# Conv state by single-element transfers to and from the layout by channel, in place of transposes on TensorE

## What was changed

The state is read by 16 transfers, one for each row, straight into `stT` by channel: element (j, p) of a row goes to partition p, block j. `stT` now lies in the part of `raw0` behind the 1,024 columns that sections A to F use, and the transfers are issued by ScalarE's queue near the start. The new state is written by 10 such transfers from `cs`, issued by ScalarE's queue between F and G. The transposes, their evictions and the row buffers are gone. In both directions a piece of a transfer is one element of 4 bytes.

```diff
--- before.py
+++ after.py
@@ -33,8 +33,8 @@
            F=(64, 72, 74), G=(108, 116, 118), H=(124, 132, 126))
 SIZE = dict(A=1024, V=1024, B=1024, C=1024, D=1024, E=1024, F=1024, G=WMAX, H=1280)
 
-M_B, M_C, M_F, M_G = 3, 19, 35, 36
-L_C, L_F, L_S, L_H, L_Y = 8, 16, 18, 24, 26
+M_B, M_C, M_G = 3, 19, 35
+L_C, L_F, L_H, L_Y = 8, 16, 18, 20
 MERGES = LV + 1
 
 
@@ -108,6 +108,8 @@
     raw = [r(f"raw{i}", [128, WMAX]) for i in range(2)]
     whi = [r(f"whi{i}", [128, WMAX], fr) for i in range(2)]
     wlo = [r(f"wlo{i}", [128, WMAX], fr) for i in range(2)]
+
+    stT = at("stT", [128, FC, 16], 1024 * 4)
     r = Region(33792, 49152)
     NCST = consts.shape[1]
     CST0 = r.at
@@ -223,9 +225,6 @@
     gg = r("gg", [128, TT])
     part = r("part", [128, FC, NS])
     cs = at("cs", [128, FC, 10], H0 + 16640)
-    stT = at("stT", [128, FC, 16], A0 + 40000)
-    strow = at("strow", [16, FF], A0 + 48000)
-    csr = at("csr", [10, FF], F0)
 
     r = Region((CST0 + 4 * offs["cos"] + 31) // 32 * 32, CST0 + 4 * NCST + 4 * LV * 64)
     pxh = r("pxh", [128, 2, TT], fr)
@@ -431,11 +430,6 @@
             for it in range(2):
                 for k in range(4):
                     load("H", k, it, [wpg_v[:, :, it * 4 + k, :], wpl_v[:, :, it * 4 + k, :]])
-                if it == 0:
-                    for b in range(2):
-                        sp.wait_ge(lv_free[b], L_H // 2)
-                    sp.dma_start(conv_prompt[0, 0], csr[0:2, :]).then_inc(stored, 16)
-                    sp.dma_start(conv_sample[0, :, 1, :], csr[2:10, :]).then_inc(stored, 16)
             yp = y_prompt[0].rearrange("(i p) n -> p i n", p=128)
 
             for i in range(5):
@@ -448,7 +442,7 @@
             sp.wait_ge(xt_stored, 16)
             sp.wait_ge(ss_stored, 80)
             sp.wait_ge(rsm_stored, 80)
-            sp.wait_ge(stored, 16 * 11)
+            sp.wait_ge(stored, 16 * 19)
 
 
         @block.tensor
@@ -728,12 +722,6 @@
                               start=True, stop=True).then_inc(lv_full, 1)
 
 
-            pe.wait_ge(st_loaded, 16)
-            wait_misc(M_F, 0, 0, 0)
-            for j in range(FC):
-                mm = pe.transpose(mb[:, j * 16:(j + 1) * 16], strow[:, j * 128:(j + 1) * 128],
-                                  ident[0:16, 0:16])
-            mm.then_inc(misc_full, 1)
             product("F", 0, 0, 0, 0, C8, 0, xbh, xbl, chunk_wait=lambda c: pe.wait_ge(xb_lo, c + 1))
             mean_square(0)
             for k in range(1, 4):
@@ -748,22 +736,9 @@
                 product("G", k, it, k % 2, k // 2, range(11 * (k % 2), 11 * (k % 2) + 11), 0, ach, acl,
                         first=k % 2 == 0, last=k % 2 == 1, tper=2)
 
-            def conv_rows(n):
-
-                pe.wait_ge(lv_free[n % 2], L_S // 2 + n // 2)
-                for j in range(4 * n, min(4 * n + 4, FC)):
-                    mm = pe.transpose(lvb[0:10, n % 2, (j % 4) * 128:(j % 4 + 1) * 128], cs[:, j, :], ident)
-                mm.then_inc(lv_full, 1)
-
-            with pe.Fori(0, 3) as it:
+            with pe.Fori(0, 4) as it:
                 for k in range(4):
                     half_sum(k, it)
-            pe.wait_ge(cs_ready, FC)
-            for k in range(4):
-                half_sum(k, 3)
-                if k < 3:
-                    conv_rows(2 * k)
-                    conv_rows(2 * k + 1)
 
             def wait_bank(n):
 
@@ -870,6 +845,10 @@
             hi("A", 1, 0)
             act.wait_ge(vec_ready, 1)
             act.activation(lbt[:, 1:3, :], lbt[:, 1:3, :], ACT.Exp).then_inc(lb_exp, 1)
+            for row in range(2 * NS):
+
+                act.dma_start(stT[:, :, row], state_conv[0, row // 2, row % 2].rearrange("(j p) -> p j", p=128),
+                              allow_slow_non_contiguous=True).then_inc(st_loaded, 16)
 
             act.sem_inc(v_taken, 1)
             for it in range(2):
@@ -1053,8 +1032,6 @@
                            ACT.Copy).then_inc(p_hi, 1)
 
 
-            act.dma_start(strow[:], state_conv[0].rearrange("b w n -> (b w) n")).then_inc(st_loaded, 16)
-
             def residual(sec, tile, it, per, gain):
 
                 j = it * per + tile
@@ -1075,8 +1052,6 @@
                     ahead("E", k, it)
                     residual("E", k, it, 4, 16)
 
-            act.wait_ge(misc_full, M_F + 1)
-            act.activation(stT[:].rearrange("p a b -> p (a b)"), mb[:, 0:FC * 16], ACT.Copy).then_inc(misc_free, 1)
             inverse_rms(0)
 
             def ffn(it, nxt=None):
@@ -1100,17 +1075,21 @@
             with act.Fori(0, 10) as it:
                 ffn(it)
             ffn(10, "G")
+
+            act.wait_ge(cs_ready, FC)
+            for w in range(2):
+                act.dma_start(conv_prompt[0, 0, w].rearrange("(j p) -> p j", p=128), cs[:, :, w],
+                              allow_slow_non_contiguous=True).then_inc(stored, 16)
+            for b in range(NS):
+                act.dma_start(conv_sample[0, b, 1].rearrange("(j p) -> p j", p=128), cs[:, :, 2 + b],
+                              allow_slow_non_contiguous=True).then_inc(stored, 16)
+
             def down(it, nxt=None):
                 for k in range(4):
                     done("G", k, it)
                     ahead("G", k, it, nxt)
                     if k % 2:
                         residual("G", k // 2, it, 2, 24)
-                    if nxt and k < 3:
-                        w = min(512, FF - 2 * k * 512)
-                        act.wait_ge(lv_full, L_S + 2 * k + 1)
-                        act.activation(csr[:, 2 * k * 512:2 * k * 512 + w], lvb[0:10, 0, 0:w],
-                                       ACT.Copy).then_inc(lv_free[0], 1)
 
             with act.Fori(0, 3) as it:
                 down(it)
@@ -1452,7 +1431,7 @@
                 step(dve.reciprocal(rstd[:], rstd[:]))
 
 
-            dve.wait_ge(misc_free, M_F + 1)
+            dve.wait_ge(st_loaded, 32 * NS)
             old = stT[:].rearrange("p j (b w) -> p j b w", w=2)
 
             def tap(i):
@@ -1503,11 +1482,6 @@
                     ahead("G", k, it, nxt)
                     if k % 2:
                         low()
-                    if nxt and k < 3:
-                        n = 2 * k + 1
-                        w = min(512, FF - n * 512)
-                        dve.wait_ge(lv_full, L_S + n + 1)
-                        dve.tensor_copy(csr[:, n * 512:n * 512 + w], lvb[0:10, 1, 0:w]).then_inc(lv_free[1], 1)
 
             with dve.Fori(0, 3) as it:
                 down(it)
```

## The computation

```python
def _layer(h, p, s_hg0, s_ret0, conv0, ...):
    ...                                   # mixer: HGRN2 branch, retention branch, output projection
    xn = _rmsnorm(h, g_ffn)
    a, g = jnp.split(xn @ w_up, 2, axis=-1)                   # (tokens, 2816) each
    padded = jnp.concatenate([conv0.astype(a.dtype), a], axis=1)
    ac = conv_b + sum(padded[:, j:j + l, :] * conv_w[j] for j in range(CONV_W))
    conv_new = padded[:, -(CONV_W - 1):, :]
    h = h + (jax.nn.gelu(ac) * g) @ w_down
    ...                                   # per-layer embedding with its gate
    return h, s_hg, s_ret, conv_new
```

## Baseline

| | |
|---|---|
| time, median of 3 runs | 937.84 us (936.68 to 938.04) |
| the profiled execution's own time | 936.62 us |
| its span | 934.8 us |
| TensorE matmul busy | 911.3 us (97%) |
| VectorE busy | 523.9 us (56%) |
| ScalarE busy | 388.7 us (42%) |
| GpSimd busy | 236.0 us (25%) |
| DMA, mean over the span | 101 GB/s |
| granted TensorE clock, mean | 0.995 |

### One profiled run, no edit

One profiled execution on the slowest core, in us unless ns is written; L12 is line 12 of the kernel. 1 busy time (PEld: TensorE's weight loads), 2 busy tenths in 40 slices (PEclk: granted clock), 3 DMA queues, 4 the chain that ended last, 5 costly groups with the idle time before them and its releaser, 6 DMA issues. The chain is left out here.

```text
span 934.8 us, 20997 instructions
## 1 busy us (share of the span) xinstructions
PE 911.3 (97%) x7950; PEld 896.8 (96%) x7950; DVE 523.9 (56%) x613; ACT 388.7 (42%) x518; POOL 236.0 (25%) x289
## 2 busy tenths in 40 slices
PE   6999999999999999999999999999999999999996
PEld 5999988999999999999999999999999999999995
DVE  6432267777655655566566655555556433435653
ACT  7323356446345544323344444444443322213433
POOL 0006076777211010002631111111111021212341
PEclk9999999999999999999999999999999999999998
DMA  6333533233254434633323333333333333332212
GB/s 223 93 91 90 180 92 80 79 90 79 79 137 112 127 97 135 199 117 99 90 68 91 90 90 90 91 90 94 94 94 105 102 93 93 93 90 70 81 54 91
DMA packets 176471, 94.72 MB, mean 101 GB/s; under 512 B 17888, under 2 KB 174960, under 8 KB 176016
## 3 DMA queue, kind: packets, MB, share of 16 engines
q1 hardware_dynamic: 149698, 80.61, 29.0%
q10 hardware_dynamic: 26736, 13.60, 5.5%
HBM read 86.25 MB, written 8.03 MB: 101 GB/s over the span
## 5 line engine op out<-in xcount | busy, mean ns | idle before, releaser
L832 ACT ACTIVATE whi<-raw 128x1024 fp32r<-128x1024 f32 (+2 forms) x132 | 146.9, 1113 | 351.0 <-PE acc L486 350.2
L1169 DVE TENSOR_TENSOR wlo<-raw,whi 128x1024 fp32r<-128x1024 f32 (+2 forms) x132 | 195.7, 1482 | 172.3 <-ACT whi L832 172.3
L486 PE MATMUL acc<-xah,whi 128*128 128x260 f32 x896 | 186.9, 290 | 0.0
L486 PE MATMUL acc<-xah,wlo 128*128 128x260 f32 x896 | 180.2, 283 | 0.0
L486 PE MATMUL acc<-xal,whi 128*128 128x260 f32 x896 | 179.7, 282 | 0.0
L486 PE MATMUL acc<-xbh,whi 128*128 128x260 f32 x816 | 165.3, 284 | 0.8 <-issue 0.8
L486 PE MATMUL acc<-xbh,wlo 128*128 128x260 f32 x816 | 164.4, 283 | 0.0
L486 PE MATMUL acc<-xbl,whi 128*128 128x260 f32 x816 | 164.2, 283 | 0.0
L486 PEld LDWEIGHTS acc<-xah,whi 128*128 128x128 f32 x896 | 137.9, 189 | 3.3 <-issue 1.9
L486 PEld LDWEIGHTS acc<-xal,whi 128*128 128x128 f32 x896 | 137.9, 188 | 0.0
L486 PEld LDWEIGHTS acc<-xah,wlo 128*128 128x128 f32 x896 | 137.8, 188 | 0.0
(11 more groups left out here) (287 smaller groups left out, 1183.4 us busy)
## 6 DMA issues: line engine op xcount, KB each, us to landing
raw<-in_w_in SPq DMA_DIRECT2D x96, 256.0 KB, 3.1
raw<-in_w_up SPq DMA_DIRECT2D x88, 256.0 KB, 3.1
raw<-in_w_down SPq DMA_DIRECT2D x16, 384.0 KB, 3.3
raw<-in_w_down SPq DMA_DIRECT2D x16, 320.0 KB, 3.7
raw<-in_w_out SPq DMA_DIRECT2D x16, 256.0 KB, 3.0
raw<-in_w_ple_gate SPq DMA_DIRECT2D x8, 512.0 KB, 3.8
x_transposed<-xstg SPq DMA_DIRECT2D x1, 2080.0 KB, 7.5
hT<-x_transposed ACTq DMA_DIRECT2D x1, 2080.0 KB, 7.9
```

Source lines behind the costliest of these rows:

```text
L486: mm = pe.matmul(sums[:, b, 0:HT], wt[slot][:, w], xx[:, c, b * HT:(b + 1) * HT], start=first and i == 0 and q == 0, stop=last and i == n ...
L832: act.activation(whi[k % 2][:, 0:n], raw[k % 2][:, 0:n], ACT.Copy).then_inc(hi_ready, 1)
L1169: dve.tensor_tensor(wlo[k % 2][:, 0:n], raw[k % 2][:, 0:n], whi[k % 2][:, 0:n].bitcast(fp), SUB).then_inc(lo_ready, 1)
```

## A guess before measuring

TensorE was taken to bound the kernel nearly everywhere. A gain of 3.5 us would give 934.3 us; a loss of 52 us, taken from up to 120, made it 986 us, slower, range 933.5 to 1090 us.

## Timing with the edit

New time over old: 1.0945, so slower.

The kernel became slower: 1024.53 us median of 4 runs (1021.94 to 1032.77) against 937.27 us (936.68 to 938.04), ratio 1.0945, 95% interval 1.0916 to 1.0974, or 87 us. The profiled execution took 1032.77 us, the longest of the four, with a span of 1031.0 us; by spans the difference is 96.2 us.

A forecast was written before the change was run, and what follows sets the result against it.

The forecast's parts named there:

- TensorE bounds the kernel, and what keeps ScalarE from converting weights puts time on it: At the changed stretches TensorE has no gap, busy 911.3 of 934.8 us overall, so delays to ScalarE's weight conversions can add time.
- Its lead of two tiles: At the loads and at the stores, TensorE, two weight tiles ahead, can cover only some 10 us of ScalarE's hold each.
- The gain of the transposes taken away: Removing 22 transposes of the old state, some 1.3 us, and 22 for the new, about 2.2 us, gains 3.5 us.
- The sixteen loads, said to need 87 us: Just after the start, 16 loads at about 5.4 us each hold ScalarE if its queue accepts only as it drains.
- The ten stores, said to need 54 us: Before the down projection, 10 stores at the loads' price, about 5.4 us each, hold ScalarE if its queue accepts only as it drains.
- The halving of the largest loss, 120 us, to 52: For loads and stores together, less than half of the loss of up to 120 us was taken: 52 us before the gain.
- elements may be quicker than packets: On ScalarE's queue, single elements may move faster than packets of 512 bytes; a reason for taking 52 us, no size of its own.
- the queue may hold several: ScalarE's queue may hold several transfers at once; a reason for taking 52 us, no size of its own.
- The other side, 934.3 us with all issues taken in at 0.4 us each: All 26 issues, 6.4 and 4 us, hide in ScalarE's waits per tile; chance of faster by over 0.2%: 0.28.

## Looking back

### Why the prediction was right in outcome, and which term was mis-sized

The forecast was 986 us, slower, with a range of 933.5 to 1090; the kernel took 1024.5 us. Direction and range held. The loss was larger than said, 87 us for 49, and at the stores its mechanism was only half of what happens. Part of the closeness is luck: of the time that the transfers were said to need, that of the loads was three times too long (87 us against 30 held) and that of the stores too short (54 against 75 held), so that the two errors partly cancel.

**Main cause.** The ten stores that write the new state to HBM by single elements of 4 bytes cost most: with them alone the kernel took 1006.9 us against 938.0, 69 us more. With the sixteen loads by single elements alone it took 962.5 us, 24.5 us more. The two sum to 93 us, against 87 for the whole change; the 6 us between are not explained. The number of single pieces is what costs: the same 26 transfers in 128 pieces each cost nothing.

**TensorE bounds the kernel, and what keeps ScalarE from converting weights puts time on it: right, but not the whole.** TensorE waited 23.4 and 68.2 us, at exactly the two places of the transfers, and nowhere else of note. Its lead of two tiles, said to cover some 10 us at each place, covered 6.3 us at the loads (29.7 us held, 23.4 of gap) and 9.8 us at the stores (74.5 and 64.7).

**The gain of the transposes taken away, said to be 3.5 us: near.** With all transfers kept but cut into pieces of 22 elements the kernel took 935.7 us, 2.3 us under the kernel before. That is the gain of the missing transposes net of 26 cheap issues.

**The sixteen loads, said to need 87 us at 31 ns a packet, the mean price on ScalarE's queue: the mechanism held, the size did not.** ScalarE's queue took new transfers only as fast as old ones drained, as feared, but 15 loads took 29.65 us, that is 1.98 us each or 11 ns for each of an engine's 176 elements (a third of the price used). The trace of the kernel before had a nearer row: in the stretch from 118 to 125 us, 1,040 packets of 256 bytes on average took 0.169 x 7 us x 16 / 1,040 = 18 ns each.

```profile
q10 hardware_dynamic: 1040, 0.26, 16.9%
```

That the hold is the cause is shown by spreading the same loads over sixteen tiles: each issue then took 0.375 us, and TensorE was busy through the whole stretch from 25 to 118 us.

**The ten stores, said to need 54 us: too small, and a path was missing.** The step that failed is "what keeps ScalarE from its conversions" as the only way to lose time, with one price for loads and stores. ScalarE's queue was held 74.8 us by the ten, 9.1 us a store from the third on. That is 52 ns for each of an engine's 176 elements, early ones beside weight packets among them. From 780 to 820 us, with hardly a packet of weights, 15,444 elements were recorded, one per 41 ns and engine (the share is above 100% because records overlap):

```profile
q10 hardware_dynamic: 15444, 0.06, 140.0%
```

That is nearly four times the price of a load's element. In the kernel with only the stores by single elements, a destination in SBUF made the same ten transfers of 2,816 pieces cost 9.0 us in place of 68.9, one piece every 11 ns, so the write to HBM is what is dear, not the number of pieces alone. And it is dear for others: while such writes are under way a packet of weights of about 512 bytes takes 95 to 143 ns in place of 28, where beside the spread loads it took 32 ns with and without them. So the weights themselves are late. Issuing the ten stores from GpSimd, which takes the hold from ScalarE entirely but also bundles the elements in other packets (640 for all ten), brought back 8 us only (999.0 against 1006.9). Spreading them on ScalarE's queue over the half tiles of the down projection, where no issue is held either, left 45.5 us (983.6 us). In the full change both effects lie over each other: ScalarE is held 74.5 us, and behind the hold it waits another 17.0 us for weights that landed 17 to 18 us after their issue, against 3.6 in the kernel before; TensorE stood still 3.5 us more for them. The hold is what the trace names, yet at the stores its removal brought back 8 us by another issuer and 23 us by spreading, of 69; at the loads it is everything.

The Trainium skill, in "DMA: Bandwidth & Descriptors", section "Issuing engines are not separate DMA queues", says that transfers from any engine run on the same 16 DMA engines and interleave, so that another issuer saves sequencer time only; the GpSimd run agrees, with 61 of 69 us left (its other packets are part of that run, so the two are not told apart). The same page's section "Specifications" says that below 512 bytes the DMA engines read, modify and write; the runs show a large difference between HBM and SBUF as the destination (41 against 11 ns), but none of them shows the reading itself: the profile pages before and after both give 86.25 MB read from HBM. Pieces of 88 bytes are below 512 too and cost nothing, at 128 a transfer.

**The halving of the largest loss, 120 us, to 52** rested on two reasons, that elements may be quicker than packets, and that the queue may hold several. The first was true for loads and false for stores; the second is true for two transfers. Unhalved, 87 + 54 = 141 us of drain compare with 103 us of held queue, 29.7 + 73.0.

**The other side, 934.3 us with all issues taken in at 0.4 us each**, did not occur for single elements. It is what happened with pieces of 88 bytes.

Left open: why element writes slow the reads of weights. The run with spread stores shows that the effect outlasts the packets. Its first store was issued at 737.3 us on idle DMA engines, and by 741 us 2,761 of its packets had been recorded, at 0.642 x 4 us x 16 / 2,761 = 15 ns each. The weights issued from 740.5 us on then landed after 17.1 and 21.4 us, where 3.3 and 3.7 are usual. Until the second store was issued at 746.1 us, 138 packets of weights had come, all behind 744 us; a tile of 384 KB has some 770. From 747 to 752 us the weights' queue held the engines 84.5% of the time for 404 packets, 167 ns each, although no packet of a store is recorded there; those of the second store appear from 757 us on. In order: 737 to 741 us, then 740 to 747 us, then 747 to 752 us:

```profile
q10 hardware_dynamic: 2761, 0.01, 64.2%
...
raw<-in_w_down SPq DMA_DIRECT2D x1, 384.0 KB, 17.1
raw<-in_w_down SPq DMA_DIRECT2D x1, 320.0 KB, 21.4
...
DMA packets 404, 0.21 MB, mean 41 GB/s; under 512 B 0, under 2 KB 404, under 8 KB 404
...
q1 hardware_dynamic: 404, 0.21, 84.5%
```

So by its own records a lone store looks nearly as quick as a load, and a backlog beyond the recorded packets is likely. Whether it sits in the DMA engines or at HBM was not tried, nor was whether writes farther apart than neighbouring elements are cheaper.

### What to carry to other kernels

Price a transfer by its pieces for each engine and by its direction: here 11 ns for an element read from HBM or moved within SBUF, 41 ns for one written to HBM in a burst, and then three to five times the usual time for a packet of weights beside it. Read the price of a store from what comes late behind it, not from its own packets: the first of the spread stores was recorded within 4 us and made weights some 14 us late. Such loads could be hidden by spreading them out in an issuing queue that has work to do. Such stores could not be hidden beside a stream of weights, neither by another issuer (61 us left) nor by spreading (45.5 us left), so turn the data to contiguous runs first: 22 transposes, an estimated 2.2 us from eight that take 0.80 us, stand against 69 us. A wait named "issue" says that the queue was held, but take it away in a run before calling it the cause.

### What was unexpected of the hardware

- Writes of 4 bytes to HBM slow other queues' reads: weight packets of 28 ns took 95 ns beside spread stores, 143 ns beside a burst from GpSimd. Loads of 4 bytes did not (32 ns).
- Ten transfers of 2,816 pieces cost 69 us of kernel time into HBM and 9 us into SBUF.
- Pieces of 88 bytes in place of 4, the same 26 transfers with as many bytes, cost nothing: 935.7 against 1024.5 us.
- ScalarE's queue took two single-element stores within 1.8 us and was held from the third on.
- The first spread store's packets were recorded at 15 ns each, nearly all by 741 us, and weights issued at 740.5 us landed 17 us later.
